# Attention values projected before the gated values, decay matrices before the attention-key norms, both triangular halves solved inside the projection stretch

### What is the reference?

```python
h = rmsnorm(h_res, norm1_g[l])
proj = h @ w_in[l]
(fq, fk, fv, f_logit, gq, gk, gv, b_logit, a_logit, gz, gate_logit) = jnp.split(proj, IN_SPLIT, axis=-1)
fq = rmsnorm(fq, fox_q_norm_g[l]); fk = rmsnorm(fk, fox_k_norm_g[l])      # per head of 64
y_a = fox_attention(fq, fk, fv, log_f) @ w_branch_a[l]
gq, gk, gv = split(silu(causal_dwconv(concatenate([gq, gk, gv]), gdn_conv_w[l])))
gq, gk = l2norm(gq) * GDN_HEAD_DIM ** -0.5, l2norm(gk)
o_b = gated_delta_rule(gq, gk, gv, beta, g)                               # the heart of it, per chunk:
#   M = (kb @ k.T) * decay_strict;  A = M + I
#   u_hat = triangular_solve(A, v * beta);  w = triangular_solve(A, kb * exp(G))
#   step: U = u - w @ S;  o = qg @ S + a @ U;  S = S * gC + kd.T @ U
mixed = gates[0] * y_a + gates[1] * ((rmsnorm(o_b) * silu(gz)) @ w_branch_b[l])
h_res = h_res + mixed @ w_out[l]
# then a gated MLP with a causal depthwise convolution
```

### What does the change do?

The units of `fv` come before those of `v`; the side steps of the decay matrices (`head_g`, `head_b`, `mats`) start right behind the gated-key norms, with the attention-key sums after two heads and the attention-key norms strewn among the rest; in the odd quarters two side steps are issued one after the other instead of one. Half 0 is now solved by GpSimd from unit 15 on, five steps for each unit, half 1 by VectorE from unit 18, third quarter, two steps for each quarter, and none is left for the attention. The lanes, the mask and the head-wise queries get other buffers so that they can be filled early.

```diff
 KV = ([("k", j) for j in range(HEADS)] + [("fk", b) for b in range(FOX_BLOCKS)]
-      + [("v", j) for j in range(HEADS)] + [("fv", b) for b in range(FOX_BLOCKS)])
+      + [("fv", b) for b in range(FOX_BLOCKS)] + [("v", j) for j in range(HEADS)])
...
-FIRST_FK, FIRST_FV = HEADS, 2 * HEADS + FOX_BLOCKS
-FIRST_V = HEADS + FOX_BLOCKS
+FIRST_FK, FIRST_FV, FIRST_V = HEADS, HEADS + FOX_BLOCKS, HEADS + 2 * FOX_BLOCKS
...
-LOAD_AT = [(len(KV) - 3, 0), (len(KV) - 4, 1)]
-SOLVE_AT = (len(KV) - 3, 0)
-SOLVE_REST_AT = (len(KV) - 1, 2)
-SOLVES_PER_HEAD = 2
+LOAD_AT = [(FIRST_V - 1, 0), (FIRST_V + 1, 2)]
+POOL_SOLVE_AT = FIRST_V - 1
+SOLVE_AT = (FIRST_V + 2, 2)
+FK_AFTER = 2
...
-    side += [("k_norm", i) for i in range(HEADS - 1)] + [("head_g", 0)]
-    side += [("fk_sum", b) for b in range(0, FOX_BLOCKS, 2)] + [("fk_root", 0)]
-    side += [("k_norm", HEADS - 1), ("head_b", 0)] + [("fk_norm", b) for b in range(FOX_BLOCKS)] + [("mats", 0)]
...
-    for m in range(1, HEADS):
+    side += [("k_norm", i) for i in range(HEADS)]
+    for m in range(HEADS):
+        if m == FK_AFTER:
+            side += [("fk_sum", b) for b in range(0, FOX_BLOCKS, 2)] + [("fk_root", 0)]
         side += [("head_g", m), ("head_b", m), ("mats", m)]
+        if m > FK_AFTER:
+            side += [("fk_norm", b) for b in range(FOX_BLOCKS) if b == m - FK_AFTER - 1]
...
-            if q == 1 and FIRST_FV + 1 <= u:
+            if q == 1 and FIRST_FV + 1 <= u <= FIRST_V:
                 steps.append(("turn_v", u - 1 - FIRST_FV))
...
-            if (u, q) >= (HEADS + 1, 2) and side:
-                side_step()
+            for _ in range(1 + q % 2):
+                if (u, q) >= (HEADS + 1, 2) and side:
+                    side_step()
...
-            if SOLVE_AT <= (u, q) < SOLVE_REST_AT:
+            if SOLVE_AT <= (u, q):
                 steps += solve[0:2]
                 solve = solve[2:]
-            if u == len(KV) and q == 0:
+            if (u, q) == (FIRST_V + 3, 0):
                 steps += [("mask", 0), ("fox_in", 0)]
...
 # GpSimd
-                if u >= len(KV) - 3:
+                if u == FIRST_V:
+                    pool.wait_ge(SIDE_FREE, SIDE_NO[("turn_v", FOX_BLOCKS - 1)] + 1)
+                    pool.wait_ge(sem("w_lo"), u + 1)
+                    nc.gpsimd.memset(fv_in[:], 0.0).then_inc(sem("lanes_zeroed1"), 1)
+                    pool.wait_ge(sem("lanes_zeroed1"), 1)
+                if POOL_SOLVE_AT <= u <= solve_after(SOLVE):
                     pool.wait_ge(sem("w_lo"), u + 1)
                     for j in range(1, SOLVE + 1):
                         if solve_after(j) == u:
-                            solve(pool, nc.gpsimd, 1, j)
-                    if u < len(KV) - 1:
-                        pool.wait_ge(sem("solved1"), POOL_SOLVES * (u - len(KV) + 4))
+                            solve(pool, nc.gpsimd, 0, j)
+                    pool.wait_ge(sem("solved0"), min(POOL_SOLVES * (u - POOL_SOLVE_AT + 1), SOLVE))
+                if u == solve_after(SOLVE):
+                    pool.dma_start(tri_solved[0], lanes[0]).then_inc(sem("tri_stored0"), 16)
...
 # VectorE, attention
-                if n:
-                    for j in SOLVES_LEFT[(n - 1) * SOLVES_PER_HEAD:n * SOLVES_PER_HEAD]:
-                        solve(dve, nc.vector, 0, j)
-
```

More of the change, by code:

```diff
@@ L97, in window_schedule @@
     side += [("k_root", 0), ("tok", 0)]
-    side += [("k_norm", i) for i in range(HEADS - 1)] + [("head_g", 0)]
-    side += [("fk_sum", b) for b in range(0, FOX_BLOCKS, 2)] + [("fk_root", 0)]
-    side += [("k_norm", HEADS - 1), ("head_b", 0)] + [("fk_norm", b) for b in range(FOX_BLOCKS)] + [("mats", 0)]
-    between = {("fk_root", 0): ("fk_rec", 0), ("k_norm", HEADS - 1): ("fk_rec", 1), ("head_b", 0): ("fk_split", 0)}
-    for m in range(1, HEADS):
+    side += [("k_norm", i) for i in range(HEADS)]
+    for m in range(HEADS):
+        if m == FK_AFTER:
+            side += [("fk_sum", b) for b in range(0, FOX_BLOCKS, 2)] + [("fk_root", 0)]
         side += [("head_g", m), ("head_b", m), ("mats", m)]
+        if m > FK_AFTER:
+            side += [("fk_norm", b) for b in range(FOX_BLOCKS) if b == m - FK_AFTER - 1]
+    between = {("fk_root", 0): ("fk_rec", 0), ("head_g", FK_AFTER): ("fk_rec", 1), ("head_b", FK_AFTER): ("fk_split", 0)}
     side += [("q_norm", 0), ("pause", 0), ("fq_norm", 0)]
+    assert sum(s[0] == "fk_norm" for s in side) == FOX_BLOCKS
     def side_step():
@@ L168, in window_schedule @@
         side_step()
+    assert not solve
     steps += [("aqk", 0)]
-    return steps, [j for _, j in solve]
-STEPS, SOLVES_LEFT = window_schedule()
+    return steps
+STEPS = window_schedule()
 SIDE_STEPS = [s for s in STEPS if s[0] in ("first", "k_root", "tok", "q_norm", "fq_norm", "k_norm", "fk_root", "fk_norm", "head_g", "head_b",
@@ L277, in build_trunk @@
             nf_hl = sb(mixing, "nf_hl", [P, L], F32R)
-            g_hl = sb(mixing, "g_hl", [P, L], F32R)
+            with ExitStack() as g_rows:
+                g_hl = sb(g_rows, "g_hl", [P, L], F32R)
+            fq_head = sb(mixing, "fq_head", [P, FOX_HEADS, OWN])
             b_hl = sb(mixing, "b_hl", [P, L], F32R)
@@ L310, in build_trunk @@
             with ExitStack() as attention:
-                fq_head = sb(attention, "fq_head", [P, FOX_HEADS, OWN])
-                ident_r = sb(attention, "ident_r", [TP, OWN], F32R)
-                mask_r = sb(attention, "mask_r", [TP, L], F32R)
                 prob = sb(attention, "prob", [OWN, 3, L])
@@ L444, in taps_over_tokens @@
             return prm[:, at:at + HEADS].unsqueeze(2).broadcast_to([P, HEADS, OWN])
-        mask_raw = x_own[0:OWN, :, :].rearrange("p k t -> p (k t)")
+        mask_raw = own_root[0:OWN, :, :].rearrange("p k t -> p (k t)")
+        mask_r, ident_r = b_hl[0:TP, :], n_hl[0:TP, 0:OWN]
+        LANE_HEADS, OUTER_HEAD = slice(HEADS - 2, HEADS), HEADS - 3
         lanes = [b[0:LANES, :, :].rearrange("p a t -> p (a t)")[:, 0:TB * TB].rearrange("p (s t) -> p s t", t=TB)
-                 for b in (conv_out, work)]
+                 for b in (v_c[:, LANE_HEADS, :], fv_in)]
         merge_mx = state[0:TP, :, :, :].rearrange("p s h d -> p (s h d)")[:, 0:2 * MERGE * 2 * TB].rearrange(
@@ L456, in outer @@
             at = j % 2 * (TB * TB // 4)
-            buf = decay.rearrange("p n t -> p (n t)") if half else tanh_out
+            buf = decay.rearrange("p n t -> p (n t)") if half else v_c[:, OUTER_HEAD, :]
             return buf[0:LANES, at:at + rows * cols].rearrange("p (s t) -> p s t", t=cols)
@@ L517, in from_lanes @@
             def from_lanes(half):
-                sp.wait_ge(sem(f"solved{half}"), SOLVE)
-                sp.dma_start(tri_solved[half], lanes[half]).then_inc(sem("tri_stored"), 16)
-                sp.wait_ge(sem("tri_stored"), 16 * (half + 1))
+                if half:
+                    sp.wait_ge(sem(f"solved{half}"), SOLVE)
+                    sp.dma_start(tri_solved[half], lanes[half]).then_inc(sem("tri_stored1"), 16)
+                sp.wait_ge(sem(f"tri_stored{half}"), 16)
                 sp.wait_ge(sem("kv_done"), len(KV))
@@ L573, in solve_after @@
             def solve_after(j):
-                return min(len(KV) - 3 + (j - 1) // POOL_SOLVES, len(KV) - 1)
+                return POOL_SOLVE_AT + (j - 1) // POOL_SOLVES
             for u in range(len(KV)):
@@ L583, in _ @@
                         input_low(pool, nc.gpsimd, k)
[L584 to L588, removed]
-                if u >= len(KV) - 3:
+                if u == HEADS:
+                    pool.wait_ge(sem("n1_h"), KD)
+                    pool.wait_ge(sem("w_lo"), u + 1)
+                    nc.gpsimd.memset(v_c[:, LANE_HEADS, :], 0.0).then_inc(sem("lanes_zeroed0"), 1)
+                if u == FIRST_V:
+                    pool.wait_ge(SIDE_FREE, SIDE_NO[("turn_v", FOX_BLOCKS - 1)] + 1)
+                    pool.wait_ge(sem("w_lo"), u + 1)
+                    nc.gpsimd.memset(fv_in[:], 0.0).then_inc(sem("lanes_zeroed1"), 1)
+                    pool.wait_ge(sem("lanes_zeroed1"), 1)
+                if POOL_SOLVE_AT <= u <= solve_after(SOLVE):
                     pool.wait_ge(sem("w_lo"), u + 1)
@@ L593, in _ @@
                         if solve_after(j) == u:
-                            solve(pool, nc.gpsimd, 1, j)
-                    if u < len(KV) - 1:
-                        pool.wait_ge(sem("solved1"), POOL_SOLVES * (u - len(KV) + 4))
+                            solve(pool, nc.gpsimd, 0, j)
+                    pool.wait_ge(sem("solved0"), min(POOL_SOLVES * (u - POOL_SOLVE_AT + 1), SOLVE))
+                if u == solve_after(SOLVE):
+                    pool.dma_start(tri_solved[0], lanes[0]).then_inc(sem("tri_stored0"), 16)
             pool.wait_ge(SIDE_FREE, len(SIDE_STEPS))
-            pool.wait_ge(sem("solved1"), SOLVE)
             nc.gpsimd.memset(inv[0:TB, :, :, TB:], 0.0).then_inc(sem("inv_zeroed"), 1)
@@ L602, in _ @@
             nc.gpsimd.memset(inv_t_wide[:], 0.0).then_inc(sem("inv_zeroed"), 1)
```

(34 more changed lines are left out.)

### What did one profiled run look like?

One profiled execution on the slowest core, in us unless ns is written; L12 is line 12 of the kernel. 1 busy time (PEld: TensorE's weight loads), 2 busy tenths in 40 slices (PEclk: granted clock), 3 DMA queues, 4 the chain that ended last, 5 costly groups with the idle time before them and its releaser, 6 DMA issues.

```text
span 564.7 us, 10015 instructions; the slowest of 8 cores (555.3 to 565.4 us)
## 1 busy us (share of the span) xinstructions
PE 507.0 (90%) x4232; PEld 482.2 (85%) x4232; DVE 317.0 (56%) x543; ACT 175.8 (31%) x294; POOL 132.1 (23%) x114
## 2 busy tenths in 40 slices
PE   0399999999999999999659989999998999999984
PEld 0299999999999999999647788899998899999852
DVE  3853883473166644679966542499333233346692
ACT  3545525232544434421012322111311110022560
POOL 1733221313113212149870020000001000001252
PEclk9999999999999999999875965699898999999987
DMA  8904343533433434444000560300297876987900
GB/s 238 311 2 158 115 137 105 196 115 111 127 135 113 153 111 130 130 110 150 11 0 21 157 191 3 147 1 2 78 323 299 304 300 222 288 328 250 329 1 19
DMA packets 32160, 83.60 MB, mean 148 GB/s; under 512 B 12067, under 2 KB 12067, under 8 KB 32117
## 3 DMA queue, kind: packets, MB, share of 16 engines
q1 hardware_dynamic: 26072, 80.55, 42.2%
q10 hardware_dynamic: 5693, 1.15, 1.1%
q0 software_dynamic: 352, 1.28, 0.7%
HBM read 81.62 MB, written 1.36 MB: 147 GB/s over the span
## 4 chain that ended last, share of the span: by engine, by line
PE 74%; DVE 15%; issue 3%; ACT 3%; DMA 2%; POOLq 1%; POOL 0%; ACTq 0%; DVEq 0%
PE ps L624 20%; PE ps L1043 13%; PE ps L676 8%; PE ps L977 7%; DVE tanh_out L471 3%; DVE conv_out L475 2%; PE ps L908 2%; PE ps L932 2%; PE ps L881 2%; PE ps L890 2%; PE ps L819 2%; PE ps L634 2%; PE ps L943 2%; PE ps L919 2%; DMA prm<-in_params 1%
## 5 line engine op out<-in xcount | busy, mean ns | idle before, releaser
L579 POOL TENSOR_TENSOR w_lo<-ring,w_hi 128x1024 fp32r<-128x1024 f32 x24 | 58.1, 2422 | 148.8 <-ACT w_hi L1091 148.6
L624 PE MATMUL ps<-h_hi,w_hi 128*128 128x268 f32 (+1 forms) x384 | 83.3, 298 | 0.7 <-POOL w_lo L579 0.7
L624 PE MATMUL ps<-h_lo,w_hi 128*128 128x268 f32 (+1 forms) x384 | 79.2, 288 | 0.0
L624 PE MATMUL ps<-h_hi,w_lo 128*128 128x268 f32 (+1 forms) x384 | 79.1, 287 | 0.0
L676 PE MATMUL ps<-h_own,ring 128*128 128x66 f32 (+1 forms) x576 | 68.1, 272 | 0.0
L676 PEld LDWEIGHTS ps<-h_own,ring 128*128 128x128 f32 x576 | 67.4, 192 | 0.0
L624 PEld LDWEIGHTS ps<-h_hi,w_hi 128*128 128x128 f32 x384 | 61.1, 191 | 1.8 <-POOL w_lo L579 1.1
L624 PEld LDWEIGHTS ps<-h_lo,w_hi 128*128 128x128 f32 x384 | 60.6, 191 | 0.0
L624 PEld LDWEIGHTS ps<-h_hi,w_lo 128*128 128x128 f32 x384 | 60.4, 190 | 0.0
L1532 DVE SCALAR_TENSOR_TENSOR conv_out<-ps,prm,conv_out 128x528 f32<-128x528 f32 x48 | 36.6, 763 | 19.1 <-ACT conv_out L1151 18.0
L505 POOL TENSOR_TENSOR mlp_lo<-ring,mlp_hi 128x1024 fp32r<-128x1024 f32 x2 | 4.7, 2352 | 175.4 <-ACT mlp_hi L1359 175.4
(11 more groups left out here) (293 smaller groups left out, 1003.5 us busy)
## 6 DMA issues: line engine op xcount, KB each, us to landing
ring<-in_w_units SPq DMA_DIRECT2D x86, 512.0 KB, 4.5
late<-in_w_units SPq DMA_DIRECT2D x8, 2048.0 KB, 10.0
m_mem<-in_w_units SPq DMA_DIRECT2D x4, 2048.0 KB, 9.4
v_mem<-in_w_units SPq DMA_DIRECT2D x4, 1536.0 KB, 8.8
x_in<-in_x_t SPq DMA_DIRECT2D x4, 528.0 KB, 8.7
x_t_blocks<-tri_solved SPq DMA_DIRECT2D x6, 96.0 KB, 2.5
sel_raw<-in_selects POOLq DMA_DIRECT2D x1, 512.0 KB, 12.0
small_raw<-in_w_small SPq DMA_DIRECT2D x1, 384.0 KB, 11.0
```

What stands on the lines that cost most here:

```text
L579: nc.gpsimd.tensor_tensor(w_lo[:, u % 2, :], ring[:, slot, :], w_hi[:, u % 2, :].bitcast(F32), ALU.subtract).then_inc(sem("w_lo"), 1)
L624: mm = nc.tensor.matmul(out[:, half, :], a(s, k), x[:, k, HALO - halo + half * HL:HALO + (half + 1) * HL], start=start and n == 0, stop=st ...
```

### How long did it take before?

| What | us |
|---|---|
| median of 3 runs | 565.03 |
| the profiled execution, its own time | 567.86 |
| its span (page; slowest of 8 cores, 555.3 to 565.4) | 564.7 |
| TensorE busy, share of the span | 507.0 (90%) |
| VectorE busy, share of the span | 317.0 (56%) |
| GpSimd busy, share of the span | 132.1 (23%) |
| 100 to 200 us: TensorE busy of 100.00, granted clock | 98.33, 1.00 |
| 260 to 280 us: TensorE busy of 20.00, granted clock | 15.55, 0.93 |
| 280 to 300 us: TensorE busy of 20.00, granted clock | 12.48, 0.67 |
| 300 to 320 us: TensorE busy of 20.00, granted clock | 19.07, 0.80 |
| last attention value product ends; first merge product starts | 322.32; 324.11 |

### What happened to the run time?

The edit cost 4.4% of the run time.

| | time, us (median) | ratio to the kernel before (95% interval) |
|---|---|---|
| before | 565.08 (563.86 to 566.25, 4 runs) | |
| changed | 589.95 (588.46 to 591.28, 4 runs) | 1.044 (1.0405 to 1.0474) |

The account below looks back on a forecast made before the run. TensorE was taken to bound the projection stretch. About 16 us gained against about 21 us lost made about 5 us more than before: 570 us predicted, between 556 and 580, with chance 0.53 for slower.

Parts of the forecast that it names:

- The waits between side steps: Projection stretch: 14 pairs on one PSUM pair plus 4 value transposes make TensorE wait about 18 times, about 18 us lost.
- forecast for a decay row: Projection stretch: a side step pair with a decay spread first makes TensorE wait 1.3 us.
- The loss inside the stretch: Projection stretch: side-step waits 18 us, VectorE falling behind some 3 us, GpSimd fitting nearly; together about 21 us lost.
- to fit nearly: Projection stretch: GpSimd's five elimination steps a unit fit nearly, with no loss counted for them.
- The gain of 16 us: After the stretch: gap removed about 9 us, attention 6 us shorter, merges 1 us sooner; together about 16 us gained.
- The other side: Double side steps cost only about 0.5 us each, VectorE keeps up, gap and attention's clock decide: 556 us; faster: chance 0.37.

### Why was the prediction right in direction and wrong in size?

The main cause of the 24.9 us: the change issues two side steps (norms, row spreads and matrices, strewn between the products of the projection stretch) in a row in the odd quarters, and value transposes straight before them, all on one PSUM pair. TensorE, which is busy nearly all the time there, stands still until VectorE has read the step before: 18 waits of side steps, 20.1 us on core 7. With products put between the side steps, and all else of the change left as it is, the kernel took 569.92 us instead of 589.95: 20.0 us came back. On core 7 the waits of side steps fell from 20.1 to 8.0 us, and the loss to a lower clock, told of below, from about 7 to 3.4 us.

**The waits between side steps** were forecast as about 18 waits and 18 us; the trace of core 7 shows 18 waits and 20.1 us. This step was right. Two of them are longer than forecast: 2.4 us behind the transposes of the token rows, which VectorE reads only after the work on the key roots, and 2.8 us behind the first decay row, where a table load of 1.28 us on ScalarE stands in the way; 1.3 us was the forecast for a decay row.

**The loss inside the stretch, "together about 21 us" from the waits of side steps (18), VectorE (3) and GpSimd (nothing), is the step that failed**; the stretch grew by 35.6 us on core 7, by 32.2 on core 0, from which the forecast was read, and by 39.6 on core 5, the slowest of the changed kernel. Two terms were missing or too small:

- The clock was not priced. Behind most of the waits of 1.7 to 2.8 us (all five on core 5, three of five on core 7) the granted clock fell from 1.00 to 0.50, its lower level of 1.2 GHz: pairs of products that are 0.24 us apart at the full clock are 0.44 us apart there. By the granted clock of the stages that is about 7 us of the stretch on core 7 and about 12 us on core 5. With useless products issued in the waits between side steps the clock stayed at 1.00 from 120 to 160 us (0.91 and 0.83 in the changed kernel), and the kernel took 584.85 us, 5.1 us less with more work. The Trainium skill, "TensorE: Matmul & The Clock Gate", Part 1, says that the chip sets the clock by how busy TensorE has been and names these two levels; the trace agrees, with a granted clock of 1.00 or 0.50 that fell behind waits.
- GpSimd was said to fit nearly, at no cost, and VectorE to cost 3 us. GpSimd cost 5.3 us on core 7: ahead of the longest wait, 2.8 us, it waits for the last value transpose, clears the lanes, makes five elimination steps and only then the next low weights, which TensorE needs. VectorE cost 2.6 us on core 7; on core 5 GpSimd cost 3.0 and VectorE 5.4. With the eliminations left out the kernel took 580.58 us, 9.4 us less.

On core 7 these terms, the waits (28.0 us where there had been 4.0) and the clock, make 31.0 of the 35.6 us; 1.7 more have other reasons (0.9 stand ahead of the change, 0.8 are value transposes that now come earlier), and 2.9 stay open.

**The gain of 16 us** (9 from the gap before the attention, 6 from a shorter attention, 1 from earlier merges) came out on the core that it was read from: on core 0 the three are 9.3, 5.9 and 1.3 us. It did not carry over to the others. On core 7 they are 8.8, 2.2 and nothing, and on core 5, the slowest of the changed kernel, 8.8, a loss of 0.7, and 0.4. The gap was much the same on all three; the attention was not. Before the change it took 36.3 us on core 0, the slowest core then, but 32.6 on cores 5 and 7, from the first scores to the start of its last products.

**The other side**, that pairs cost only 0.5 us each because some of the waits are there already, is refuted. The kernel before had 4.0 us of waits in the stretch, and when it was given nine pairs and nothing else they waited 7.4 us, 0.8 each, and it took 570.13 us, about 4.5 us more than without.

With side steps held apart and eliminations left out together the kernel took 564.21 us, within its interval the same as before. Without these two costs the loss is gone. That does not clear the order of the units: this kernel also has the gap of 9 us closed, and its stretch is still 11.2 us longer than before on core 7. What the order costs by itself was not measured. The early eliminations, which close the gap, cost 6 to 9 us where they now stand (569.92 to 564.21 us with the side steps held apart, 589.95 to 580.58 without that). Whether another place for them gains was not tried.

### What carries over to other kernels?

Where several small steps share one accumulator pair, the price of issuing two in a row is the time until the other engine has read the first; put products of the main work between them, and count the pairs before you move steps forward. On an engine that is busy all the time, a wait is dearer than its length when the clock falls behind it. And read the stage that is to be won on several cores: here the attention became 5.9 us shorter on the core that was slowest before, and 0.7 us longer on the one that was slowest after.

### What was not expected of the hardware?

- On core 5 the granted clock fell to half at all five waits of 2.4 to 2.8 us in the stretch, and once at two of 1.05 and 1.11 us close together (products 0.44 us apart from 184.41 us on), though not at a like pair at 214 to 216 us. On core 7 it fell at two waits of 2.4 and 2.8 us and at one of 1.70, but one of 2.83 us (before the product at 238.21 us) and one of 1.89 left it at 1.00. Single waits of 0.8 to 1.3 us left it at 1.00 on both. So cores that run the same program lose the clock at different waits; why one wait costs it and a longer one does not is not shown.
- VectorE's elimination operation of 240 elements took 0.73 us beside GpSimd's eliminations, 0.41 us without them and 2.48 us when a low weight of GpSimd (2.46 us) had begun just before. The Trainium skill, "SBUF — State Buffer", section "SBUF: two separate sides", says that the port which VectorE and GpSimd share is held for a whole instruction; the 2.48 us agree: VectorE began 0.25 us after GpSimd and ended 0.27 us after it.
